# Moving the low halves of the weights from VectorE's queue to GpSimd's in a two-layer encoder

## Chip, core and metric

One Trainium2 chip, one core. The metric is the time of one execution in device microseconds (us); lower is better. The engines are TensorE (PE in the profile, PEld its weight loads), VectorE (DVE), ScalarE (ACT), GpSimd (POOL) and SyncE (SP), which issues most of the DMAs. Each runs its own queue in order, and they are kept in step by semaphores that the kernel counts by hand.

## The reference

256 tokens of width 1024 go through two layers. In each layer:

```
u = rmsnorm(h);  proj = u @ w_in                      # 1024 x 7168
y_conv = silu(layernorm(conv31(a * sigmoid(g)))) @ w_conv_out
y_attn = diff_attention(q, k, v) @ w_attn_out         # 8 heads, two softmaxes each: p0 - lam * p1
h = h + (sigmoid(gc) * y_conv + sigmoid(ga) * y_attn) @ w_out
h = h + cross_attention(rmsnorm(h), rmsnorm(mem))     # w_xq, w_xkv, w_xo, 4 heads
h = h + top-2 mixture of 32 experts (rmsnorm(h))      # w1, w3: 1024 x 512, w2: 512 x 1024
```

All is float32. At the end stands one more rmsnorm.

## The kernel before

**Dense weights in two halves.** TensorE multiplies the dense weights in a faster format with fewer bits (fp32r). To keep the accuracy, each weight tile is split: the high half is the weight rounded to that format, the low half is the weight minus its high half. The activations are split in the same way (operand_split), and a product is three products: high x high, high x low, low x high.

**Slabs and quarters.** The dense weights of a layer arrive as 28 slabs of 2 MB (1024 x 512), in the order of the list SLABS: xk0, a0, g0, a1, g1, q0, ... xo1. SyncE loads them in turn into 2 landing slots of a ring of 6 slots. Each slab has 4 quarters of 128x1024, so a layer has NQ = 112. Of each quarter

- ScalarE copies the landed weights to the high half (`split_to`, L687) and counts up w_hi. It waits first until TensorE has used the quarter four before this one (w_used), since there are SPLITS = 4 split buffers;
- VectorE subtracts: landed minus high gives the low half (`low_to`, L1030), which counts up w_lo. `low_ahead(job)` is a call of `low_to` for all quarters up to four past the last one that the job needs. These calls are spread by hand through VectorE's program;
- TensorE waits for w_hi, does the products with the high half, waits for w_lo and does the products with the low half. In column jobs (`columns`, L1502, L1503, L1507) the weights are the stationary side, 24 matmuls of 256 columns a quarter. In row jobs (`row_jobs`, L1536, L1537, L1542) they are the moving side, 12 matmuls of 512 columns;
- GpSimd holds the bookkeeping: after the fourth quarter of a slab it waits for w_lo and counts up split_out (L610, L611), on which SyncE waits (L547) before it loads the slab after the next into that slot. Near the end of a layer it frees slots for the experts (L616, L618). It computes nothing there. At the third quarter it issues the load of the next memory operand, behind waits for mem_lo and for two stores.

**Order of the stages in a layer.** Memory operand (ScalarE L746, VectorE L1089) and first xk columns; norm; conv and q, k, v projections with rope; attention in 16 steps; then the projections of attention, conv, merge and cross-attention; router; then the experts, 16 pairs whose 12 MB of weights each are streamed through the ring.

**A step of attention.** TensorE: scores of step s+1 (L1644), one quarter of the gate weights in `columns`, values of step s-1 (L1663), and the turn of the mix of step s (L1653). VectorE: row maximum of step s+1 (L1184), one subtraction of a quarter (L1030), reciprocals and a scale (L1199, L1200), the second map scaled (L1201), the mix of both maps (L1205), every other step a copy of gates from PSUM (L1211). ScalarE: one high half (L687), two exponentials (L822), the copy of the turned mix (L827). After the last step VectorE squares and sums the rows (L1217, L1218), forms the variance (L1219), ScalarE takes the root (L839), and VectorE takes its reciprocal (L1222) and scales the rows (L1223), for which TensorE waits before it turns them (L1699).

Of the kernel before, what the change touches and what calls it, by code (L numbers as in the profile page):

```python
# [95 lines left out]
QUARTERS = 4  # L96
# [134 lines left out]
def encoder(nc, consts, x, mem, positions, norm_mix_g, w_in, conv_dw, conv_db, conv_ln_g, conv_ln_b, w_conv_out,  # L231
# [4 lines left out]
    with ExitStack() as ctx:  # L236
# [343 lines left out]
        def _(pool):  # L580
# [15 lines left out]
            with pool.Fori(0, LAYERS) as L:  # L596
# [5 lines left out]
                for k in range(NQ):  # L602

                    if k == SPLITS - 1:

                        pool.wait_ge(mem_lo, 4)
                        pool.wait_ge(st_msto, 16 * LAYERS)
                        pool.dma_start(memT[:], mem_t_dram[L].rearrange("p (c t) -> p c t", c=DC)).then_inc(mt_in, 16)
                    if k % QUARTERS == QUARTERS - 1:
                        pool.wait_ge(w_lo, k + 1)  # L610
                        pool.sem_inc(split_out, 1)  # L611
                    if k == QUARTERS * (len(SLABS) - 1) - 1:

# [342 lines left out]
        def _(dve):  # L956
# [64 lines left out]
            with dve.Fori(0, LAYERS) as L:  # L1021
                ch = Chain(dve, dch)

                low_done = [0]

                def low_to(q):

                    for k in range(low_done[0], min(q, NQ)):
                        dve.wait_ge(w_hi, k + 1)
                        dve.tensor_tensor(split_quarter(k, 1), landed_quarter(k), split_quarter(k, 0).bitcast(F32),  # L1030
                                          ALU.subtract).then_inc(w_lo, 1)
                    low_done[0] = max(low_done[0], q)

                def low_ahead(job):

                    low_to(LAST_QUARTER[job] + SPLITS)

# [54 lines left out]
                low_to(1)  # L1092
                dve.tensor_copy(cur[:, 0:K_WR], pk[:, L, 0:K_WR]).then_inc(cur_ready, 1)
                dve.wait_ge(cur_ready, 1)
                low_to(2)
                norm(0)
                low_to(SPLITS)
                low_ahead("xk.1")
# [3 lines left out]
                def gated(j):  # L1102

                    job, s, half = f"a.{j}", j % 2, j // 2
                    low_ahead(f"g.{j}")
                    dve.wait_ge(sig_ready, j + 1)
                    dve.wait_ge(full[bank(job)], turn(job))
                    dve.tensor_tensor(glu[:, s, half * SLAB:(half + 1) * SLAB], ps[:, bank(job), :],
                                      sg[:, j % 2].rearrange("p c t -> p (c t)"), ALU.mult).then_inc(glu_ready, 1)
                    dve.wait_ge(glu_ready, j + 1)  # L1110
                    dve.sem_inc(free[bank(job)], 1)
# [38 lines left out]
                low_ahead("q.0")  # L1150
# [10 lines left out]
                for j in range(8):  # L1161
                    job = f"q.{j}" if j < 4 else f"k.{j - 4}"
                    dst = (qT if j < 4 else kT)[:, 2 * (j % 4):2 * (j % 4) + 2, :]
                    low_ahead(job)
# [8 lines left out]
                    if j == 2:  # L1173
                        low_ahead("q.3")
                        row_stats()
                    if j == 3:
                        low_ahead("k.0")
                        row_scale()
                for j in range(4):
                    low_ahead(f"v.{j}")  # L1180
# [9 lines left out]
                for s in range(ATTN_STEPS):  # L1190
                    if s + 1 < ATTN_STEPS:
                        row_max(s + 1)
                    low_to(QUARTERS * SLABS.index("gc0") + s + 3)
# [26 lines left out]
                low_to(QUARTERS * SLABS.index("xk1") + 4)  # L1220
# [5 lines left out]
                low_ahead("xk.2")  # L1226
# [5 lines left out]
                low_ahead("xk.3")  # L1232
                low_ahead("ao.1")
# [5 lines left out]
                for j in range(4):  # L1239
                    job = f"ao.{j}"  # L1240
                    low_ahead(job)
# [5 lines left out]
                for j in range(4):  # L1247
                    job = f"co.{j}"
                    low_ahead(job)
# [11 lines left out]
                def add_to_h(kind, base):  # L1261
                    for j in range(4):

                        job, s, half = f"{kind}{j}", j % 2, j // 2
                        low_ahead(job)
# [10 lines left out]
                low_ahead("xv.0")  # L1276
                turned_low("nx", x_s, R_X, DC + 4)
                low_ahead("xv.2")
                for j in range(3):
                    low_ahead(f"xq.{j}")  # L1280
# [25 lines left out]
                low_ahead("xq.3")  # L1306
                low_to(QUARTERS * (len(SLABS) - 1))
# [596 lines left out]
```

## Time and profile before

| | |
|---|---|
| median of 3 runs | 1843.89 us (1843.47 to 1849.21) |
| the profiled execution | 1849.21 us |
| its span, first to last instruction | 1847.5 us |
| mean granted TensorE clock | 0.931 of full |
| bytes moved by DMA | 530.9 MB, 287 GB/s over the span |

The profile is of one execution. Busy times are of an engine's own instructions; matmuls are pipelined, so a matmul's mean time is longer than the distance between two of them. Line numbers (L1030) are those of the kernel before.

### The profile page before, as it was taken

What the parts mean: (1) busy time and instruction counts of PE and PEld (TensorE: products, weight loads), DVE (VectorE), ACT (ScalarE), POOL (GpSimd) and SP (SyncE); (2) the same over time, 40 slices, a digit from 0 to 9 for tenths busy, and PEclk for the clock granted to TensorE, in tenths of its full rate; (3) what the DMA queues carried; (4) which work ended last, traced back from release to release, by engine and by line L of the source; (5) the groups of instructions that cost most, each with busy time, mean ns of one, the idle gap of its engine ahead of it and who ended that gap; (6) DMA issues with size and microseconds to landing.
All of it is one profiled execution on the core that took longest, in us unless ns stands there. A gap on an engine that the chain in (4) does not pass through costs nothing.

```text
span 1847.5 us, 24365 instructions
## 1 busy us (share of the span) xinstructions
PE 1520.0 (82%) x9684; PEld 1026.5 (56%) x9684; DVE 618.7 (33%) x995; ACT 530.9 (29%) x805; POOL 20.8 (1%) x29
## 2 busy tenths in 40 slices
PE   4999989998876777767689999899988777776765
PEld 4778889886432333323267788898853233332322
DVE  5447676644000000000044557675531000000001
ACT  5535555543200000000054355545422000000001
POOL 2000000000000000000000000000000000000000
PEclk9999999999898988889889999999989898888988
DMA  8533334754799999999944243257359999999995
GB/s 273 181 110 137 137 106 169 273 183 185 289 426 423 427 422 425 423 424 425 416 149 157 88 167 137 92 196 269 128 233 396 422 425 422 425 423 425 426 423 238
DMA packets 108258, 530.91 MB, mean 287 GB/s; under 512 B 8025, under 2 KB 8217, under 8 KB 66711
## 3 DMA queue, kind: packets, MB, share of 16 engines
q1 hardware_dynamic: 105152, 523.26, 70.9%
q0 software_dynamic: 1296, 5.33, 0.8%
q10 hardware_dynamic: 1740, 1.37, 0.3%
q8 instruction: 46, 0.75, 0.2%
q14 instruction: 24, 0.19, 0.0%
HBM read 526.79 MB, written 3.15 MB: 287 GB/s over the span
## 4 chain that ended last, share of the span: by engine, by line
PE 55%; DMA 35%; DVE 4%; ACT 2%; issue 1%; ACTq 1%; SPq 1%; DVEq 0%; PEldq 0%; POOL 0%; POOLq 0%
DMA ring<-in_w_dram 35%; PE ps L1866 10%; PE ps L1502 7%; PE ps L1503 6%; PE ps L1507 6%; PE ps L1536 5%; PE ps L1537 5%; PE ps L1542 5%; PE ps L1837 2%; PE ps L1580 1%; PE ps L1821 1%; PE ps L1644 1%; PE ps L1876 1%; PE ps L1663 1%; PE ps L1613 1%
## 5 line engine op out<-in xcount | busy, mean ns | idle before, releaser
L1030 DVE TENSOR_TENSOR weight_split<-ring,weight_split 128x1024 fp32r<-128x1024 f32 x224 | 270.7, 1222 | 153.6 <-ACT weight_split L687 150.8
L687 ACT ACTIVATE weight_split<-ring 128x1024 fp32r<-128x1024 f32 x224 | 235.8, 1059 | 233.9 <-PE ps L1542 104.4
L1837 PE MATMUL ps<-ring,big 128*32 128x512 f32 x2048 | 245.8, 625 | 62.7 <-DMA ring<-in_w_dram 35.6
L1866 PE MATMUL ps<-ring,big 128*32 128x512 f32 x1024 | 175.7, 849 | 118.0 <-DMA ring<-in_w_dram 113.2
L1502 PE MATMUL ps<-operand_split,weight_split 128*128 128x256 f32 x896 | 232.8, 297 | 16.4 <-DVE operand_split L1089 15.7
L1503 PE MATMUL ps<-operand_split,weight_split 128*128 128x256 f32 x896 | 222.3, 285 | 0.0
L1837 PEld LDWEIGHTS ps<-ring,big 128*32 128x32 f32 x2048 | 75.5, 114 | 211.9 <-issue 211.5
L1502 PEld LDWEIGHTS ps<-operand_split,weight_split 128*128 128x128 f32 x896 | 173.7, 194 | 31.3 <-issue 31.2
L1503 PEld LDWEIGHTS ps<-operand_split,weight_split 128*128 128x128 f32 x896 | 173.8, 194 | 3.5 <-issue 3.4
L1866 PEld LDWEIGHTS ps<-ring,big 128*32 128x32 f32 x1024 | 45.2, 149 | 226.1 <-issue 220.3
L915 ACT ACTIVATE big<-ps,cst 128x256 f32<-128x256 f32 x32 | 15.1, 473 | 527.2 <-PE ps L1826 527.2
L1536 PE MATMUL ps<-weight_split,operand_split 128*128 128x512 f32 x384 | 152.9, 398 | 3.4 <-issue 3.4
L1537 PE MATMUL ps<-weight_split,operand_split 128*128 128x512 f32 x384 | 150.5, 392 | 0.0
L1876 PE MATMUL ps<-big 128*128 128x512 f32 x256 | 118.4, 605 | 25.9 <-DVE big L1410 25.9
L1821 PEld LDWEIGHTS ps<-big 128*128 128x128 f32 x1024 | 125.7, 201 | 21.7 <-issue 14.4
L1408 DVE TENSOR_TENSOR big<-big,ps 128x256 f32<-128x256 f32 x32 | 13.5, 421 | 366.2 <-ACT big L923 366.2
L1821 PE MATMUL ps<-big 128*128 128x64 f32 x1024 | 124.6, 283 | 7.2 <-DVE big L1392 7.2
L1507 PE MATMUL ps<-operand_split,weight_split 128*128 128x256 f32 x896 | 127.0, 285 | 0.0
L1507 PEld LDWEIGHTS ps<-operand_split,weight_split 128*128 128x128 f32 x896 | 117.0, 194 | 0.0
L919 ACT ACTIVATE big<-ps 128x512 f32<-128x512 f32 x32 | 33.2, 1038 | 282.4 <-PE ps L1837 282.4
L1410 DVE COPY big<-ps 128x512 f32<-128x512 f32 x32 | 22.1, 692 | 266.7 <-PE ps L1866 266.7
L1542 PE MATMUL ps<-weight_split,operand_split 128*128 128x512 f32 x384 | 103.4, 391 | 0.0
(230 smaller groups left out, 1425.7 us busy)
## 6 DMA issues: line engine op xcount, KB each, us to landing
ring<-in_w_dram SPq DMA_DIRECT2D x248, 1024.0 KB, 17.2
ring<-in_w_dram SPq DMA_DIRECT2D x64, 2048.0 KB, 19.4
ring<-in_w_in_dram SPq DMA_DIRECT2D x28, 2048.0 KB, 7.9
ring<-in_w_xkv_dram SPq DMA_DIRECT2D x8, 2048.0 KB, 8.0
ring<-in_w_attn_out_dram SPq DMA_DIRECT2D x4, 2048.0 KB, 7.9
ring<-in_w_conv_out_dram SPq DMA_DIRECT2D x4, 2048.0 KB, 7.8
ring<-in_w_out_dram SPq DMA_DIRECT2D x4, 2048.0 KB, 8.0
big<-in_w_dram SPq DMA_DIRECT2D x8, 1024.0 KB, 12.8
```

The lines of the kernel that those rows point to most:

```text
L687: act.activation(split_quarter(k, 0), landed_quarter(k), ACT.Copy).then_inc(w_hi, 1)
L1030: dve.tensor_tensor(split_quarter(k, 1), landed_quarter(k), split_quarter(k, 0).bitcast(F32), ALU.subtract).then_inc(w_lo, 1)
L1502: pe.matmul(dst, hi[:, k, :], xs[0][:, k, :], start=(k == 0), stop=False)
L1503: pe.matmul(dst, hi[:, k, :], xs[1][:, k, :], start=False, stop=False)
L1507: last = pe.matmul(dst, lo[:, k, :], xs[0][:, k, :], start=False, stop=(k == DC - 1))
L1536: pe.matmul(dst[s], xh, hi[:, k, :], start=(c == 0 and k == 0), stop=False)
L1537: pe.matmul(dst[s], xl, hi[:, k, :], start=False, stop=False)
L1542: last = pe.matmul(dst[s], xs[0][:, 2 * c + k, s * P:(s + 1) * P], lo[:, k, :], start=False, stop=(c == QUARTERS - 1 and k == 1))
L1821: last = pe.matmul(ps[:, 0, c * 2 * CAP:(c + 1) * 2 * CAP], uN[:, s, c * P:(c + 1) * P], sel[:, s].rearrange("p e s -> p (e s)"), start=(s ...
L1837: last = pe.matmul(ps[CAP * j:CAP * (j + 1), 1, :], xe[:, k, e * CAP:(e + 1) * CAP], pair_slot(j)[:, k, :], start=(k == 0), stop=(k == DC ...
L1866: last = pe.matmul(ps[CAP * j:CAP * (j + 1), 3, :], up_t[:, f, e, :], w[:, f, half * SLAB:(half + 1) * SLAB], start=(f == 0), stop=(f == F ...
L1876: last = pe.matmul(ps[:, 4 + 2 * s + half, :], scat[:, half, s * P:(s + 1) * P], y_sb, start=False, stop=True, skip_group_check=True)
```

## The change

The subtraction that makes the low half goes from VectorE's queue to GpSimd's. GpSimd's loop over the 112 quarters now waits for the high half and subtracts at its head. `low_to`, `low_ahead` and all calls of them are gone from VectorE's program; all else stands as it was.

```diff
@@ gpsimd, in the loop over the layers
                 for k in range(NQ):
+                    pool.wait_ge(w_hi, k + 1)
+                    pool.tensor_tensor(split_quarter(k, 1), landed_quarter(k), split_quarter(k, 0).bitcast(F32),
+                                       ALU.subtract).then_inc(w_lo, 1)
                     if k == SPLITS - 1:
                         pool.wait_ge(mem_lo, 4)
@@ vector
-                low_done = [0]
-                def low_to(q):
-                    for k in range(low_done[0], min(q, NQ)):
-                        dve.wait_ge(w_hi, k + 1)
-                        dve.tensor_tensor(split_quarter(k, 1), landed_quarter(k), split_quarter(k, 0).bitcast(F32),
-                                          ALU.subtract).then_inc(w_lo, 1)
-                    low_done[0] = max(low_done[0], q)
-                def low_ahead(job):
-                    low_to(LAST_QUARTER[job] + SPLITS)
...
                 for s in range(ATTN_STEPS):
                     if s + 1 < ATTN_STEPS:
                         row_max(s + 1)
-                    low_to(QUARTERS * SLABS.index("gc0") + s + 3)
                     dve.wait_ge(exp_ready, 2 * (s + 1))
...
                 dve.tensor_scalar(ssq, ssq, 1.0 / P, LN_EPS, ALU.mult, ALU.add).then_inc(o_var, 1)
-                low_to(QUARTERS * SLABS.index("xk1") + 4)
                 dve.wait_ge(o_root, 1)
```

Some 25 further calls of `low_to` and `low_ahead` go in the same way, among them those between the memory operand and the first norm, ahead of each gated product, in the rope loop and ahead of each merge and each addition to h.

## Rows read from the trace of the kernel before

**Rows 1.** The page: busy time, share of the span and instructions of each engine.

```profile
PE 1520.0 (82%) x9684; PEld 1026.5 (56%) x9684; DVE 618.7 (33%) x995; ACT 530.9 (29%) x805; POOL 20.8 (1%) x29
```

**Rows 2.** Windows, layer 0: length, busy of five engines, clock, DMA share, GB/s.

```profile
195.00:265.00 70.00, 68.40 (x537) 60.80 (x534) 51.49 (x103) 38.97 (x99) 0.00 (x0) 1.00 0.35 121
265.00:280.00 15.00, 10.45 (x74) 10.24 (x75) 12.67 (x11) 8.12 (x11) 0.00 (x0) 0.89 0.35 122
280.00:442.00 162.00, 157.68 (x1002) 143.18 (x1001) 92.86 (x111) 76.43 (x97) 0.00 (x0) 1.00 0.50 178
490.00:927.00 437.00, 318.09 (x2131) 142.11 (x2130) 36.94 (x88) 33.86 (x60) 0.00 (x0) 0.90 1.01 420
```

**Rows 3.** Waits of TensorE, 0 to 470 us: total, times, longest.

```profile
PE ps L1502 <- DVE operand_split L1089: 7.3, 1, 7.3
PE ps L1699 <- DVE big L1223: 4.6, 1, 4.6
...
PE ps L1653 <- DVE work L1205: 1.1, 1, 1.1
```

**Rows 4.** Groups by line: the page, then VectorE 30 to 440 us.

```profile
L1030 DVE TENSOR_TENSOR weight_split<-ring,weight_split 128x1024 fp32r<-128x1024 f32 x224 | 270.7, 1222 | 153.6 <-ACT weight_split L687 150.8
...
L1059 DVE TENSOR_SCALAR big<-h,small 128x1024 f32<-128x1024 f32 x2 | 1.5, 754 | 0.1
```

**Rows 5.** Groups by line of GpSimd, whole span: its only large operation.

```profile
L624 POOL COPY ring<-big 128x2048 f32<-128x2048 f32 x4 | 7.4, 1889 | 882.1 <-PEq L1845 882.1
```

**Rows 6.** ScalarE in order of time, row jobs, then column jobs: start, duration, idle before.

```profile
71.27 1.06 ACT L687 ACTIVATE weight_split<-ring 128x1024 fp32r<-128x1024 f32 x1 [1.66 <-PE ps L1542]
...
301.00 1.06 ACT L687 ACTIVATE weight_split<-ring 128x1024 fp32r<-128x1024 f32 x1 [2.53 <-DMA ring<-in_w_conv_out_dram]
...
317.47 1.06 ACT L687 ACTIVATE weight_split<-ring 128x1024 fp32r<-128x1024 f32 x1 [1.73 <-PE ps L1507]
```

**Rows 7.** A step of attention in order of time: VectorE, ScalarE, TensorE's weight loads.

```profile
231.64 1.22 DVE L1030 TENSOR_TENSOR weight_split<-ring,weight_split 128x1024 fp32r<-128x1024 f32 x1
233.22 0.35 DVE L1201 TENSOR_SCALAR work<-work,small 128x256 f32<-128x256 f32 x1
233.60 0.48 DVE L1205 SCALAR_TENSOR_TENSOR work<-work,small 128x256 f32<-128x256 f32 x1
...
231.02 1.06 ACT L687 ACTIVATE weight_split<-ring 128x1024 fp32r<-128x1024 f32 x1 [0.25 <-PEq L1483]
...
230.28 0.30 PEld L1644 LDWEIGHTS ps<-big 64*128 64x128 f32 x4 [0.17 <-issue]
230.91 0.19 PEld L1502 LDWEIGHTS ps<-operand_split,weight_split 128*128 128x128 f32 x1 [0.33 <-issue]
...
234.22 0.25 PEld L1653 LDWEIGHTS ps<-cst,work 128*128 128x128 f32 x2
234.64 0.30 PEld L1644 LDWEIGHTS ps<-big 64*128 64x128 f32 x4 [0.17 <-issue]
```

**Rows 8.** The end of attention in order of time: VectorE, ScalarE.

```profile
266.21 2.29 DVE L1217 TENSOR_TENSOR big<-big 128x2048 f32<-128x2048 f32 x1 [1.79 <-ACT big L834]
...
270.86 0.17 DVE L1219 TENSOR_SCALAR small<-small 128x16 f32<-128x16 f32 x1
270.94 2.35 DVE L1030 TENSOR_TENSOR weight_split<-ring,weight_split 128x1024 fp32r<-128x1024 f32 x2
...
273.50 2.29 DVE L1223 TENSOR_TENSOR big<-big,small 128x2048 f32<-128x2048 f32 x1
...
266.08 2.00 ACT L687 ACTIVATE weight_split<-ring 128x1024 fp32r<-128x1024 f32 x2
...
271.07 0.22 ACT L839 ACTIVATE small<-small 128x16 f32<-128x16 f32 x1 [1.69 <-DVE small L1219]
```

**Rows 9.** The start of layer 1 in order of time: ScalarE, VectorE.

```profile
933.69 1.06 ACT L687 ACTIVATE weight_split<-ring 128x1024 fp32r<-128x1024 f32 x1
...
935.30 2.50 DVE L1089 TENSOR_TENSOR operand_split<-memT,operand_split 128x512 fp32r<-128x512 f32 x4 [6.38 <-ACT operand_split L746]
```

More of the change, by code:

```diff
@@ L1090, in _ @@
                                       mem_s[0][:, 2 * j:2 * j + 2, :].bitcast(F32), ALU.subtract).then_inc(mem_lo, 1)
-                low_to(1)
                 dve.tensor_copy(cur[:, 0:K_WR], pk[:, L, 0:K_WR]).then_inc(cur_ready, 1)
                 dve.wait_ge(cur_ready, 1)
-                low_to(2)
                 norm(0)
-                low_to(SPLITS)
-                low_ahead("xk.1")
                 turned_low("nm", u_s, R_MIX, 0)
@@ L1104, in gated @@
                     job, s, half = f"a.{j}", j % 2, j // 2
-                    low_ahead(f"g.{j}")
                     dve.wait_ge(sig_ready, j + 1)
@@ L1149, in _ @@
                 products(0)
-                low_ahead("q.0")
                 products(1)
@@ L1163, in _ @@
                     dst = (qT if j < 4 else kT)[:, 2 * (j % 4):2 * (j % 4) + 2, :]
-                    low_ahead(job)
                     dve.wait_ge(qraw_ready, j + 1)
@@ L1173, in _ @@
                     if j == 2:
-                        low_ahead("q.3")
                         row_stats()
                     if j == 3:
-                        low_ahead("k.0")
                         row_scale()
-                for j in range(4):
-                    low_ahead(f"v.{j}")
                 def row_max(s):
@@ L1224, in _ @@
                                   ALU.mult).then_inc(o_norm, 1)
-                low_ahead("xk.2")
                 for j in range(4):
@@ L1230, in _ @@
                     dve.sem_inc(free[bank(f"oT{j}")], 1)
-                low_ahead("xk.3")
-                low_ahead("ao.1")
                 dve.wait_ge(conv_hi_ready, 1)
@@ L1240, in _ @@
                     job = f"ao.{j}"
-                    low_ahead(job)
                     dve.wait_ge(full[bank(job)], turn(job))
@@ L1248, in _ @@
                     job = f"co.{j}"
-                    low_ahead(job)
                     dve.wait_ge(full[bank(job)], turn(job))
@@ L1264, in add_to_h @@
                         job, s, half = f"{kind}{j}", j % 2, j // 2
-                        low_ahead(job)
                         dve.wait_ge(full[bank(job)], turn(job))
@@ L1275, in _ @@
                 norm(1)
-                low_ahead("xv.0")
                 turned_low("nx", x_s, R_X, DC + 4)
-                low_ahead("xv.2")
-                for j in range(3):
-                    low_ahead(f"xq.{j}")
                 def xmax(hd):
@@ L1305, in _ @@
                 xscale(0)
-                low_ahead("xq.3")
-                low_to(QUARTERS * (len(SLABS) - 1))
                 for hd in range(1, XHEADS):
```

## Prediction

> **What bounds the kernel now.** I read the busy line of the page first [rows 1]: TensorE is busy for 82% of the span, VectorE for 33%, ScalarE for 29%, GpSimd for 1%. That is an average over two kinds of stage, so the windows come next [rows 2]. In the dense stages of layer 0 TensorE is busy for 68.4 of 70 us in attention and 157.7 of 162 behind it, at full granted clock, and the DMA share is under a half. Only around the end of attention (265 to 280) is it busy for 10.5 of 15. In the expert stage (490 to 927) the DMA share is 1.01 and TensorE has slack. Layer 1 repeats this. So the dense stages last as long as TensorE's queue does, and the expert stage as long as its weights take to arrive. The change touches only the dense stages. What is gained or lost there moves the expert stage as a whole, because its steady stream begins only behind the dense work.
>
> Next, what TensorE waits for [rows 3]. It never waits for the low half of a weight (L1030), and the waits that concern VectorE in the dense stages are few: 7.3 us at the layer's start for the low half of the memory operand (L1089), 4.6 us for the normed attention rows (L1223), and 1.1 us once for the mixed probabilities (L1205). So the 270.7 us of subtraction that leave VectorE [rows 4] are almost all off the path that sets the end. 135 us per layer of freed VectorE time are worth what they take out of these few chains and no more.
>
> **What the change does, part by part.** It takes 224 subtractions of 128x1024 (112 per layer, 1.22 us each) from VectorE's queue and puts them in GpSimd's, in the same order, each behind the same wait on its high half. GpSimd's queue had held only waits there. The later waits on "weights_low" in that queue become waits for its own work. The signals that free a landing slot, which SP waits for, come after the same subtraction as before.
>
> *Price of the operation on GpSimd.* No row shows a two-input GpSimd operation. The nearest row is its copy of 128x2048 f32, 1.89 us [rows 5]. The subtraction reads just as many elements (twice 1024) and writes half. If both inputs can be read at once, half of that is the lower end, 0.95 us; if its arithmetic costs as much again as its reading, the upper end is 3.78 us. I take 1.9 us, since the count of elements read is the same.
> The Trainium skill (GPSIMD Engine Reference, "Elementwise — side-by-side cycle accounting") gives 4.50 us for a two-input add of 2048 f32, which by halves would be about 2.25 us; by that estimate the sum below would come to about +35 us instead of +25.6. No row here shows such an operation.
>
> *Does GpSimd keep up?* TensorE takes a quarter of a slab every 2.72 us in the row jobs and about every 2.8 in the column jobs, as the duration and the idle time of ScalarE's high halves show (1.06 with 1.66, and 1.06 with 1.73) [rows 6]. 1.9 us fits. The high half of a quarter is made when the quarter four before it has been used, so about three quarters (8 us) ahead of need; 0.7 us more for its low half are hidden by that. The slot of a slab comes free 0.7 us later, so its next DMA starts later too. The one place where ScalarE waits for a landing (2.5 us at 301.0) [rows 6] has the same lead of about two quarters behind it. Cost of these: nothing. Should the lead be gone, they would cost 0.7 us a quarter.
>
> *Attention, the place that decides.* One step takes 4.36 us [rows 7]: TensorE's score loads start at 230.28 and again at 234.64. VectorE's chain in it is the row maximum, the subtraction (231.64, 1.22), three small operations, a 128x256 scale (L1201, 233.22) and the 128x256 mix (L1205, 233.60 to 234.08). TensorE turns the mix at 234.22. TensorE's queue is full up to that point, so the chain ends only 0.14 us before it is needed. Taking the subtraction out lets the chain end at about 232.95. That gains nothing, because TensorE is still busy till 234.22.
> The other side: GpSimd now works beside L1201 and L1205. ScalarE's high half ends at 232.08, and GpSimd's subtraction starts just behind it. L1201 would run from 232.09 to 232.44, and L1205 would be ready at 232.47. Both have all their inputs in SBUF, and so has the GpSimd operation. Whether two such operations run side by side no row shows. Lower bound: they do, cost 0. Upper bound: one waits for the other's end. What hints at a shared path is that VectorE's one-input scale of 128x1024 in SBUF takes 0.75 us, and the two-input subtraction of that size 1.22 [rows 4]: the one-input form seems to use both of VectorE's ways into SBUF, and the two-input form needs both. If one of these ways is also GpSimd's, its operation runs from about 232.44 (behind L1201) to 234.34, L1205 to 234.82, and with the same 0.14 us of signalling TensorE turns the mix at 234.96 instead of 234.22: 0.74 us late, in each step, because the next scores, and with them the next row maximum, stand behind the turn. The subtraction is in 15 of 16 steps: 11.1 us per layer, 22.2 us in all. I take this end.
> The Trainium skill (SBUF — State Buffer, "Who interferes with whom") states this as a rule: a VectorE operation in a two-port mode, or with two SBUF inputs against a GpSimd operation that reads SBUF, fully blocks or is blocked until the other one ends. The trace of before has no moment in which the two engines compute together, so it neither agrees nor disagrees.
>
> *The end of attention* [rows 8]. Before L1223 stand two subtractions (270.94, 2.35 us). Their absence frees up to 1.85 us, because the root it needs is there at 271.29, and VectorE came out of the subtractions at 273.29, with the reciprocal and L1223 still to do. If the engines exclude each other, it goes the other way: L1217 (two inputs, 266.21 to 268.50) holds GpSimd back, whose two subtractions then run to 272.3. The small variance operation, ready at 270.86, waits for that. The third subtraction takes 272.55 to 274.45, and L1223 ends near 276.75 instead of 275.79: 1.0 us late per layer, 2.0 in all.
>
> *The layer's start* [rows 9]. In layer 1 the first high half is ready at 934.75, and GpSimd would subtract until 936.65. L1089, for which TensorE waits, is ready at 935.30. With exclusion it is 1.35 us late. In layer 0 GpSimd still issues its first DMAs at that time; nothing is charged.
>
> *Other VectorE operations* with two SBUF inputs (rope, merge, the conv low half) can be pushed back by up to 1.9 us each. TensorE works on jobs of 5 us or more in the meantime: nothing, and the extra load on GpSimd there goes into the lead of 8 us.
>
> **Sum.** 22.2 + 2.0 + 1.35 = 25.6 us. The profiled execution took 1849.2 us (span 1847.5), so 1874.8 on its scale. The median of the runs is 1843.9, 5.3 lower, so I forecast 1869.5.
>
> **Rivals.**
> *Side by side.* The two engines do not hold each other up, or L1205 gets in before GpSimd: it is ready at 232.47, and GpSimd need only be 0.4 us slow to start behind a high half that ends at 232.08. That margin is thin, and it decides this case. Attention stays at 4.36 us a step, and the end of attention gives 1.85 us per layer: -3.7, or 1840, which a measurement can't tell from no change (0.3%, 5.5 us). If the mix escapes only in part of the steps, it lies between this and the forecast.
> *VectorE set the step (faster).* Its ring (maximum, subtraction, mix, turn, scores, maximum again) is 4.36 us long too, with only 0.14 us of slack. If TensorE's load gaps of 0.17 and 0.33 us in a step hide a wait for it, removing the subtraction shortens the step by up to 0.5 us: 15 us over 30 steps, with the end of attention -18.7, or 1825. It decides if L1205 ends after TensorE arrives at the turn. The rows speak against it: the gaps stand before the scores and columns, not before the turn (L1653), and the wait for L1205 comes once, 1.1 us [rows 3].
> *GpSimd can't keep pace (much slower).* The point is an operation above 2.7 us. At 3.0 us with 0.1 of waking, the 48 row quarters of a layer lose 0.38 each (18), the 49 column quarters outside attention 0.3 (15), and 15 attention steps 1.84 (28), with 3 more at start and end: 64 per layer, 128 in all, 1972. At 3.78 us it would be beyond 2100.
>
> **How the numbers follow.** Exclusion with the mix blocked: 0.57, from 1852 (an operation near 1.5 us, or some steps escaping) to 1890 (an operation near 2.5). Side by side or escaping: 0.28. VectorE set the step: 0.05. GpSimd too slow: 0.10. The range runs from 1838 to 1892; it leaves out the last two. Faster than 0.3%: 0.06; within 0.3%: 0.27; slower: 0.67.
>
> **What would show it.** L1030's successor on GpSimd: its duration (1.9 expected; over 2.7 means the pace case) and 224 of them, with VectorE's busy time near 350 us unless stretched. In attention: the step in 195 to 265 at 5.1 us instead of 4.36, L1205 starting or stretched to the end of a GpSimd operation, and TensorE waiting for L1205 in 15 steps per layer. The window 265 to 280: L1223 later, not earlier. L1089 of layer 1 later by 1 us or more. The row and column jobs unchanged at 2.7 and 2.8 us a quarter. The forecast is wrong if L1201 and L1205 run beside GpSimd undisturbed, or if GpSimd starts more than 0.4 us behind the high half.

## The result and the profile after

The change makes the kernel slower by 2.9%: a median of 1899.55 us (1897.85 to 1901.55, 4 runs) against 1844.91 us (1843.47 to 1849.21, 4 runs) for the kernel before on the same chip, a ratio of 1.0292 [1.0271, 1.0315]. The forecast was 1869.5 us with a range to 1892. The sign was right and the size was not: 54.6 us were lost where 25.6 had been summed, and the time lies outside the range. The profiled spans, 1902.2 against 1847.5 us, give the same difference, 54.7. (The profiled execution of after took 1904.22 us and is not among its four runs.)

First the page of the kernel after: its busy line, which answers to [rows 1], the subtraction's group, which answers to [rows 4], and the chain of work that ended last by engine.

```profile
PE 1536.9 (81%) x9684; PEld 1035.4 (54%) x9684; DVE 486.7 (26%) x771; ACT 530.8 (28%) x805; POOL 578.4 (30%) x253
...
PE 47%; DMA 34%; DVE 13%; issue 3%; ACT 2%; ACTq 1%; SPq 1%; DVEq 0%; PEldq 0%; POOL 0%; POOLq 0%
...
L605 POOL TENSOR_TENSOR weight_split<-ring,weight_split 128x1024 fp32r<-128x1024 f32 x224 | 557.5, 2502 | 304.7 <-ACT weight_split L690 299.1
```

All 224 subtractions are on GpSimd (now L605), and GpSimd is nowhere in the chain that set the end: it is VectorE that holds 13% of it, against 4% before. VectorE's busy time should have fallen from 618.7 by the 270.7 us of L1030 [rows 4] to 348.0. It is 486.7. Nearly all of the other 139 us are not work but instructions that are held up: the profile counts an instruction that is blocked as busy, only longer than its kind needs. Of single subtractions the shortest took 2341 ns and the median one 2402. The mean of 2502 holds their own waiting too.

Next, what TensorE waits for, 0 to 500 us, total, times, longest. It answers to [rows 3].

```profile
PE ps L1466 <- DVE operand_split L1078: 10.7, 2, 7.3
PE ps L1617 <- DVE work L1182: 8.2, 15, 1.1
PE ps L1500 <- DVE operand_split L1230: 7.0, 2, 5.3
PE ps L1663 <- DVE big L1199: 4.8, 1, 4.8
```

L1078 is the memory low half (was L1089), L1182 the mix (was L1205), L1199 the scaling of the attention rows (was L1223). L1230 is new in this list: it is the low half of a merged tile (was L1259), the operand of w_out's row jobs. No line of TensorE waits for L605.

To see where the time went, I lined up the starts of TensorE's stages in both traces and took the difference at each. The table gives what each stretch added to it, in us.

| stretch | layer 0 | layer 1 | predicted, per layer |
|---|---|---|---|
| start, to the first row jobs | +4.3 | +3.9 | 0 and 1.35 |
| first row jobs and q, k, v | +2.1 | +0.6 | 0 |
| attention | +10.2 | +10.1 | +11.1 |
| attention to merge (o rows, conv) | +1.3 | +0.2 | +1.0 |
| merge, until w_out's row jobs are done | +10.0 | +9.5 | 0 |
| cross-attention | -0.8 | -0.9 | 0 |
| router and experts | +1.8 | +1.6 | 0 |

**Attention** went as forecast. The step in order of time, VectorE and then GpSimd, answers to [rows 7].

```profile
212.40 0.69 DVE L1162 TENSOR_REDUCE small<-ps 128x2 f32<-128x512 f32 x1 [0.57 <-PE ps L1608]
...
213.45 0.35 DVE L1178 TENSOR_SCALAR work<-work,small 128x256 f32<-128x256 f32 x1
213.84 2.49 DVE L1182 SCALAR_TENSOR_TENSOR work<-work,small 128x256 f32<-128x256 f32 x1
217.50 0.69 DVE L1162 TENSOR_REDUCE small<-ps 128x2 f32<-128x512 f32 x1 [1.17 <-PE ps L1608]
...
218.55 2.26 DVE L1178 TENSOR_SCALAR work<-work,small 128x256 f32<-128x256 f32 x1
220.84 0.48 DVE L1182 SCALAR_TENSOR_TENSOR work<-work,small 128x256 f32<-128x256 f32 x1
```

```profile
213.53 2.52 POOL L605 TENSOR_TENSOR weight_split<-ring,weight_split 128x1024 fp32r<-128x1024 f32 x1 [2.58 <-ACT weight_split L690]
218.27 2.39 POOL L605 TENSOR_TENSOR weight_split<-ring,weight_split 128x1024 fp32r<-128x1024 f32 x1 [2.22 <-ACT weight_split L690]
```

In the first of these steps the mix takes 2.49 us instead of 0.48, in the second the scale ahead of it takes 2.26 instead of 0.35. In each layer 14 steps are hit, 11 at the mix and 3 at the scale. Which of the two is hit depends on who was first. At 213.53 the scale is running, GpSimd follows it, and the mix waits for GpSimd. At 218.27 GpSimd is already running when the scale comes. Both ends are alike: VectorE's operation ends 0.2 to 0.3 us behind GpSimd's. Below, an operation of VectorE that GpSimd can hold up in this way is called exclusive. The first step takes 5.10 us (212.40 to 217.50), the second 5.00 (217.50 to 222.50), instead of 4.36.
The Trainium skill (SBUF — State Buffer, "Who interferes with whom") says that VectorE and GpSimd share one pair of ways into SBUF as an exclusive lock: who issues first has it for the whole instruction. The trace agrees, with 0.48 stretched to 2.49 us behind a GpSimd operation of 2.4.

**The end of attention** answers to [rows 8]: VectorE in order of time, then GpSimd.

```profile
283.13 2.29 DVE L1194 TENSOR_TENSOR big<-big 128x2048 f32<-128x2048 f32 x1 [1.79 <-ACT big L837]
285.46 2.29 DVE L1195 TENSOR_REDUCE small<-big 128x16 f32<-128x2048 f32 x1
287.78 2.26 DVE L1196 TENSOR_SCALAR small<-small 128x16 f32<-128x16 f32 x1
```

```profile
284.12 5.88 POOL L605 TENSOR_TENSOR weight_split<-ring,weight_split 128x1024 fp32r<-128x1024 f32 x2 [7.15 <-ACT weight_split L690]
```

GpSimd's pair is held back by the square (L1194) and runs until 290.00. A variance operation of 16 columns, 0.17 us of work, waits for it until 290.04. The reduction between them, with a single large input, keeps its 2.29 us. So the place the two subtractions had left was filled again.

**The layer's start** answers to [rows 9]: layer 1, VectorE and then GpSimd.

```profile
965.00 6.41 DVE L1078 TENSOR_TENSOR operand_split<-memT,operand_split 128x512 fp32r<-128x512 f32 x4 [6.85 <-ACT operand_split L749]
```

```profile
964.53 2.35 POOL L605 TENSOR_TENSOR weight_split<-ring,weight_split 128x1024 fp32r<-128x1024 f32 x1 [2.93 <-ACT weight_split L690]
967.54 2.71 POOL L605 TENSOR_TENSOR weight_split<-ring,weight_split 128x1024 fp32r<-128x1024 f32 x1 [0.67 <-ACT weight_split L690]
```

The four operations of L1078 took 2.50 us together and now take 6.41. I had let only the first of them wait, once. There is a second GpSimd operation between the first and the last of them. In layer 0, where I had charged nothing, they take 7.11 us. There the first three keep their length, and the fourth waits for two subtractions in a row (L1078 alone, 30 to 42 us, then GpSimd in order of time):

```profile
L1078 DVE TENSOR_TENSOR operand_split<-memT,operand_split x4: 687/692/5301, 31.7 to 33.5; 128x512 fp32r<-128x512 f32 x4
```

```profile
33.56 4.69 POOL L605 TENSOR_TENSOR weight_split<-ring,weight_split 128x1024 fp32r<-128x1024 f32 x2
```

The three numbers are the shortest, the median and the longest in ns. The fourth is recorded from 33.51 us, 0.05 ahead of GpSimd, and still comes second, and GpSimd's next subtraction is let in ahead of it too. So recorded starts this close do not tell who is first at the shared path, and one operation can lose twice.

**The merge stage**, which I had put at nothing. First one job of VectorE in the kernel before (its rows stand in no group ahead of the prediction), then one job and the start of the next in the kernel after, then GpSimd there.

```profile
320.35 0.69 DVE L1252 TENSOR_TENSOR big<-ps,big 128x512 f32<-128x512 f32 x1 [0.56 <-PE ps L1507]
321.19 0.69 DVE L1256 TENSOR_TENSOR operand_split<-big 128x512 fp32r<-128x512 f32 x1
321.80 0.68 DVE L1257 TENSOR_TENSOR big<-big 128x512 f32<-128x512 f32 x1
322.52 0.69 DVE L1259 TENSOR_TENSOR operand_split<-big,operand_split 128x512 fp32r<-128x512 f32 x1
...
326.11 0.69 DVE L1252 TENSOR_TENSOR big<-ps,big 128x512 f32<-128x512 f32 x1 [0.50 <-PE ps L1507]
```

```profile
340.18 0.68 DVE L1223 TENSOR_TENSOR big<-ps,big 128x512 f32<-128x512 f32 x1
341.01 2.07 DVE L1227 TENSOR_TENSOR operand_split<-big 128x512 fp32r<-128x512 f32 x1
343.00 2.90 DVE L1228 TENSOR_TENSOR big<-big 128x512 f32<-128x512 f32 x1
345.94 2.78 DVE L1230 TENSOR_TENSOR operand_split<-big,operand_split 128x512 fp32r<-128x512 f32 x1
348.64 0.68 DVE L1223 TENSOR_TENSOR big<-ps,big 128x512 f32<-128x512 f32 x1
```

```profile
334.25 11.10 POOL L605 TENSOR_TENSOR weight_split<-ring,weight_split 128x1024 fp32r<-128x1024 f32 x4 [0.18 <-POOL weight_split L605]
```

Each job has three operations in a row with both inputs in SBUF. Each of them waits for a subtraction to end: 0.69 us become 2.07 to 2.90. The first operation (L1223) reads one input from PSUM and keeps its 0.68. A job takes 8.46 us (340.18 to 348.64) instead of 5.76. TensorE can give a job in 5.76, so the lateness adds up over four jobs, and TensorE's row jobs wait for the last ones (7.0 us of the 10.0 that layer 0 loses here). The windows of the kernel after show it (length, busy time of PE, PEld, DVE, ACT, POOL, clock, DMA share, GB/s).

```profile
349.00:360.00 11.00, 9.27 (x45) 7.41 (x44) 10.67 (x7) 3.18 (x3) 10.82 (x5) 1.00 0.50 168
360.00:370.00 10.00, 4.69 (x13) 3.52 (x12) 5.41 (x2) 1.06 (x1) 4.89 (x2) 0.69 0.43 164
```

VectorE and GpSimd are both "busy" for nearly all of 349 to 360, and TensorE runs out of work. Then, with TensorE busy for 4.69 of 10 us, the granted clock of that stretch is 0.69 of full, and its first work behind the wait, from 364 to 370, runs at 0.50.

### The profile page after: what moved, and what is told of

It is laid out like the page before. It is cut to its first block, busy times and chain, and to the rows that moved or that the text cites. A ratio compares the mean times of both kernels' runs of the same rounds, so it can differ in the third digit from the quotient of the medians.

```text
span 1902.2 us, 24369 instructions
## 1 busy us (share of the span) xinstructions
PE 1536.9 (81%) x9684; PEld 1035.4 (54%) x9684; DVE 486.7 (26%) x771; ACT 530.8 (28%) x805; POOL 578.4 (30%) x253
## 4 chain that ended last, share of the span: by engine, by line
PE 47%; DMA 34%; DVE 13%; issue 3%; ACT 2%; ACTq 1%; SPq 1%; DVEq 0%; PEldq 0%; POOL 0%; POOLq 0%
DMA ring<-in_w_dram 34%; PE ps L1830 9%; PE ps L1500 4%; PE ps L1501 4%; PE ps L1471 4%; PE ps L1466 4%; PE ps L1506 4%; PE ps L1467 4%; DVE work L1182 3%; PE ps L1801 2%; PE ps L1544 1%; DVE big L1228 1%; DVE work L1178 1%; DVE operand_split L1230 1%; PE ps L1785 1%
## 5 line engine op out<-in xcount | busy, mean ns | idle before, releaser
L605 POOL TENSOR_TENSOR weight_split<-ring,weight_split 128x1024 fp32r<-128x1024 f32 x224 | 557.5, 2502 | 304.7 <-ACT weight_split L690 299.1
L1500 PE MATMUL ps<-weight_split,operand_split 128*128 128x512 f32 x384 | 156.3, 407 | 17.4 <-DVE operand_split L1230 14.1
L1501 PE MATMUL ps<-weight_split,operand_split 128*128 128x512 f32 x384 | 153.5, 400 | 0.0
L1785 PEld LDWEIGHTS ps<-big 128*128 128x128 f32 x1024 | 125.7, 201 | 22.2 <-issue 14.3
## 6 DMA issues: line engine op xcount, KB each, us to landing
ring<-in_w_dram SPq DMA_DIRECT2D x64, 2048.0 KB, 19.5
```

Of the source, the lines that this page charges most:

```text
L605: pool.tensor_tensor(split_quarter(k, 1), landed_quarter(k), split_quarter(k, 0).bitcast(F32), ALU.subtract).then_inc(w_lo, 1)
L1500: pe.matmul(dst[s], xh, hi[:, k, :], start=(c == 0 and k == 0), stop=False)
L1501: pe.matmul(dst[s], xl, hi[:, k, :], start=False, stop=False)
L1785: last = pe.matmul(ps[:, 0, c * 2 * CAP:(c + 1) * 2 * CAP], uN[:, s, c * P:(c + 1) * P], sel[:, s].rearrange("p e s -> p (e s)"), start=(s ...
```

## Experiments

The theory after the result: nearly all of the loss comes from exclusion at the three chains above (attention, start, merge), and neither GpSimd's 2.4 us nor the wait of TensorE for a low half costs anything. The rival was that a 2.4 us operation makes the weights themselves late (pace, landing slots), with the stretched VectorE operations a side effect. The two are told apart by leaving every subtraction on GpSimd and only choosing its moment.

**One place at a time.** GpSimd waits until VectorE's exclusive operation of that step is done, and subtracts then.

order_attn:

```diff
+                    gc = QUARTERS * SLABS.index("gc0")
+                    if gc + 3 <= k < gc + ATTN_STEPS + 2:
+                        pool.wait_ge(a_ready, k - gc - 1)
                     pool.wait_ge(w_hi, k + 1)
```

> All 224 subtractions stay on GpSimd; in attention each of the 15 waits until VectorE's mix (L1182 of the changed kernel) of the same step is done, so it runs in a part of the step in which VectorE has no operation with its inputs in SBUF. Exclusion theory: the attention step goes from 5.07 back to 4.36 us, the mix from 2.49 back to 0.48, and 15 steps x 0.71 x 2 layers = 21 us come back: about 1878. Rival, the low halves are late because GpSimd takes 2.4 us for each: waiting makes them later still, so the time stays at 1899 or rises.

order_merge:

```diff
+                    co = LAST_QUARTER["co.0"] + SPLITS
+                    if co <= k < co + 8:
+                        pool.wait_ge(merged_ready, (k - co) // 2 + 1)
                     pool.wait_ge(w_hi, k + 1)
```

> All subtractions on GpSimd; 8 of them, in the merge stage, wait until VectorE's three merge operations (L1227, L1228, L1230) of a job are done. Exclusion theory: a merge job goes from 8.46 us to under 7, TensorE no longer waits 7.0 us for L1230 ahead of the wo jobs and its granted clock does not fall there; the stage between the co and the nx transposes gives back most of its 10.0 and 9.5 us: about -17, 1882. It may keep 1 or 2 us, since three merge operations and two subtractions (2.1 + 4.8 us) are more than a job of 5.76 us. Rival, late low halves: no gain.

order_start:

```diff
+                    if k == 0:
+                        pool.wait_ge(mem_lo, 4)
                     pool.wait_ge(w_hi, k + 1)
```

> All subtractions on GpSimd; the first of each layer waits until VectorE's four memory subtractions (L1078) are done. Exclusion theory: L1078 falls from 7.1 and 6.4 us to 2.5; the first low half is ready 0.6 us after TensorE wants it; of the 4.3 + 1.6 us (layer 0) and 3.9 us (layer 1) lost at the start about 1 us stays in each layer: about -7, 1892. Rival, late low halves: the first low half is later, and the start gets slower.

| | median, us | ratio to before, 95% | profiled span |
|---|---|---|---|
| after | 1899.55 | 1.0292 [1.0271, 1.0315] | 1902.2 |
| order_attn | 1882.30 | 1.0179 [1.0150, 1.0209] | 1879.8 |
| order_merge | 1883.98 | 1.0175 [1.0139, 1.0211] | 1882.1 |
| order_start | 1896.99 | 1.0253 [1.0222, 1.0284] | 1896.1 |

The last three have before at 1850.04 us on their chip, so the ratios are the fair comparison. They give back 1.1%, 1.2% and 0.4%, some 21, 22 and 7 us; by the spans it is 22.4, 20.1 and 6.1. Attention and merge are well outside the intervals. The start alone overlaps with no gain (1.0284 against 1.0271), and one span does not settle 6 us either, since those of before on that chip run from 1841.9 to 1852.5. Its size rests on the starts of the stages, which lose 2.0 us in layer 0 and nothing in layer 1 up to the first row jobs where after lost 4.3 and 3.9, and on TensorE's wait for the memory low half, which in layer 0 is 7.3 us once, as in [rows 3], where after had a second one of 3.4. By the same starts, order_attn leaves +0.2 us in each layer from attention to the turn of the rows, and order_merge +1.2 in each merge stage. In order_attn the mix in the steps of attention, then GpSimd beside it:

```profile
214.05 0.49 DVE L1185 SCALAR_TENSOR_TENSOR work<-work,small 128x256 f32<-128x256 f32 x1
...
218.40 0.48 DVE L1185 SCALAR_TENSOR_TENSOR work<-work,small 128x256 f32<-128x256 f32 x1
```

```profile
214.68 2.37 POOL L608 TENSOR_TENSOR weight_split<-ring,weight_split 128x1024 fp32r<-128x1024 f32 x1 [1.98 <-DVE work L1185]
```

The operation still takes 2.37 us and the step is 4.35 us again (214.05 to 218.40). Only its moment has changed. In order_merge the exclusion is not gone but thinned out, VectorE in order of time:

```profile
352.49 2.34 DVE L1230 TENSOR_TENSOR operand_split<-big 128x512 fp32r<-128x512 f32 x1
354.76 2.88 DVE L1231 TENSOR_TENSOR big<-big 128x512 f32<-128x512 f32 x1
357.68 0.69 DVE L1233 TENSOR_TENSOR operand_split<-big,operand_split 128x512 fp32r<-128x512 f32 x1
```

Two operations of a job still meet one of its two subtractions each, the third does not. The wait of TensorE for L1233 is gone from the list.

**All places together.** order_all has the three edits, and one for the first quarter behind attention:

```diff
+                    if k == QUARTERS * SLABS.index("xk1") + 2:
+                        pool.wait_ge(o_norm, 1)
```

> The three orders together, and at the end of attention GpSimd's third last subtraction and what follows wait until VectorE has scaled the rows (L1199). All 224 subtractions still take GpSimd 2.4 us. Exclusion theory: what was lost comes back, and the end of attention gives 1.85 us per layer: 1843 plus 2 for the start minus 3.7, plus up to 4 for what is left of the rope and merge conflicts: 1842 to 1848, no measurable difference from the kernel before. Rival, GpSimd's slowness: still far above 1860.

Measured: 1849.59 us (1847.56 to 1854.77, 10 runs) against 1850.04 (1843.61 to 1854.17, 13 runs), ratio 1.0002 [0.9985, 1.0019]. The whole loss of 2.9% is gone, with all of the work still on GpSimd, though only 25 of the 112 subtractions of a layer are ordered. VectorE's busy time is still 414.6 us where 348.0 is work, so some 60 us of blocking are left, in places where it costs nothing measurable. Its group by line, and one of its waits of TensorE from 0 to 500 us:

```profile
L615 POOL TENSOR_TENSOR weight_split<-ring,weight_split 128x1024 fp32r<-128x1024 f32 x224 | 544.9, 2448 | 265.2 <-ACT weight_split L700 152.5 <-DVE work L1192 70.8 <-DVE big L1209 18.5
```

```profile
PE ps L1673 <- DVE big L1209: 2.7, 1, 2.7
```

The rival is out: 224 operations of 2.4 us cost nothing measurable. (Over the whole execution TensorE waits for L615 four times, 1.9 us in all, since the ordered subtractions come later.) The wait for the normed rows is 2.7 us instead of 4.6 [rows 3], the 1.9 us per layer that the forecast had reckoned for that place without exclusion. They are lost again elsewhere: the first row jobs of layer 0 are 1.6 us slower than before, and w_out's stage 1.3. In the first of these the granted clock between 52 and 57 us is 0.66 of full, where before had 1.00. Why the clock falls in that place no run here says.

**Is the end of attention worth anything by itself?** late_low is the kernel before, with the two subtractions ahead of the root left for later; everything stays on VectorE.

```diff
                 dve.tensor_scalar(ssq, ssq, 1.0 / P, LN_EPS, ALU.mult, ALU.add).then_inc(o_var, 1)
-                low_to(QUARTERS * SLABS.index("xk1") + 4)
                 dve.wait_ge(o_root, 1)
```

> The kernel before, all subtractions on VectorE, but the two that stand before the scaling of the attention rows (L1223) go behind it. By the reading of the end of attention, 1.85 us per layer: -3.7, about 0.2% faster, at the edge of what can be told. If VectorE's root had been what it waited for, no change.

Measured: ratio 0.9995 [0.9981, 1.0008], 1847.63 us (12 runs) against 1848.51 (17 runs): no difference. VectorE in order of time shows why.

```profile
271.36 2.29 DVE L1222 TENSOR_TENSOR big<-big,small 128x2048 f32<-128x2048 f32 x1
273.56 3.49 DVE L1030 TENSOR_TENSOR weight_split<-ring,weight_split 128x1024 fp32r<-128x1024 f32 x3
276.97 2.54 DVE L1074 SCALAR_TENSOR_TENSOR operand_split<-ps,cur,operand_split 128x512 fp32r<-128x512 f32 x3
```

The scaling of the rows starts 2.1 us earlier than in [rows 8] (0.25 of it was there before the change of order), and TensorE turns the rows 2.1 us earlier. But the low halves of the turned rows (L1074), which TensorE needs next, now stand behind three subtractions, and TensorE's columns start only 1.2 us earlier. A subtraction that is pushed past one place lands at the next; to be out of both it has to leave VectorE's queue. The rest is lost to the granted clock, right behind that start:

```profile
278.00:282.00 4.00, 4.00 (x20) 4.00 (x21) 3.34 (x4) 0.00 (x0) 0.00 (x0) 0.52 1.01 368
```

TensorE is busy throughout, at a mean clock of 0.52 of full, behind 15 us in which it was busy for 10.2. Before had 0.94 from 279 to 282, behind 14 us with 9.5 busy. Late_low comes out of it 0.4 us behind. Why the clock is low there in one kernel and not in the other is not shown.

**Which GpSimd operations exclude which of VectorE's?** Three kernels, with one run each, replace the low half of the 15 quarters of attention (which is thus left out), and nothing else of the kernel after.

copy_attn copies the landed quarter (one input to read):

```diff
-                    pool.tensor_tensor(split_quarter(k, 1), landed_quarter(k), split_quarter(k, 0).bitcast(F32), ...
+                        pool.tensor_copy(split_quarter(k, 1), landed_quarter(k)).then_inc(w_lo, 1)
```

> The changed kernel, but in the 15 attention steps GpSimd copies the landed quarter into the low half (one input, 128x1024) instead of subtracting; the low halves of these quarters are thus left out. The copy should take about 0.95 us (half of 1.89). Exclusion by any GpSimd operation that reads SBUF: the mix (L1182) is stretched to the end of the copy, by some 0.6 us, from 0.48 to about 1.1, which ends before TensorE wants it: step back to 4.36 us. Exclusion only between two-input operations: the mix stays at 0.48.

fill_attn writes zeros (nothing to read):

```diff
+                        pool.memset(split_quarter(k, 1).bitcast(F32), 0.0).then_inc(w_lo, 1)
```

> As the copy run, but GpSimd fills the low half with zeros (it only writes, about 0.9 us); the low halves of these quarters are left out. If what the engines share is the way by which the second input is read, the mix (L1182, two inputs in SBUF) stays at 0.48 us. If it is a lock on any access, it is stretched as under the copy.

fill_early does the same, but starts behind the row maximum, so as to meet the scale:

```diff
+                        pool.wait_ge(w_used, k - SPLITS + 1)
+                        pool.wait_ge(nm_ready, min(k - gc - 0, ATTN_STEPS))
+                        pool.memset(split_quarter(k, 1).bitcast(F32), 0.0).then_inc(w_lo, 1)
+                        pool.wait_ge(w_hi, k + 1)
```

> As the fill run, but the fill is released by the row maximum and so runs from about 0.1 us behind it for 0.9 us, across the start of L1178 (one input, runs at two elements a cycle). If this form also uses the shared way for writing, L1178 is stretched from 0.35 to about 0.8 us; if only reading is shared with a write-only operation left free, it stays at 0.35.

Measured: 1883.38, 1884.39 and 1877.58 us in one run each. That is near order_attn's 1882.30; single runs do not rank them, and the answer is in the rows. copy_attn, VectorE, then GpSimd:

```profile
234.28 0.89 DVE L1183 TENSOR_SCALAR work<-work,small 128x256 f32<-128x256 f32 x1
...
239.02 1.14 DVE L1187 SCALAR_TENSOR_TENSOR work<-work,small 128x256 f32<-128x256 f32 x1
```

```profile
233.98 1.04 POOL L607 CAST weight_split<-ring 128x1024 fp32r<-128x1024 f32 x1 [2.80 <-ACT weight_split L695]
238.70 1.19 POOL L607 CAST weight_split<-ring 128x1024 fp32r<-128x1024 f32 x1 [3.68 <-ACT weight_split L695]
```

fill_attn, VectorE, then GpSimd:

```profile
227.08 0.48 DVE L1187 SCALAR_TENSOR_TENSOR work<-work,small 128x256 f32<-128x256 f32 x1
...
231.05 1.16 DVE L1183 TENSOR_SCALAR work<-work,small 128x256 f32<-128x256 f32 x1
```

```profile
226.88 1.06 POOL L607 MEMSET weight_split<- 128x1024 f32 x1 [3.52 <-ACT weight_split L695]
231.11 0.95 POOL L607 MEMSET weight_split<- 128x1024 f32 x1 [3.17 <-ACT weight_split L695]
```

The copy, with one input, excludes the mix just as the subtraction does: 0.48 becomes 1.14. But it blocks it for 0.66 us and not for 2.0, and the step is back at 4.35 us. (Where the copy starts 0.3 us ahead of the scale, the scale takes 0.89.) That fits the step's slack: with the subtraction gone VectorE's chain would end at 232.95 and was needed 1.1 us later, so a block of 0.7 is hidden. What costs is how long the block is, not that there is one.
The fill, which reads nothing, tells the two VectorE forms apart. The two-input mix runs in the midst of a fill at its full speed: 227.08 to 227.56, while the fill runs until 227.94. In six of the 30 steps the two meet in this way, and the mix never takes more than 0.49 us. The one-input scale is held up by the same fill, 0.35 to 1.16 us when it is recorded 0.06 us ahead of the fill, and 0.79 when the fill is 0.3 us ahead. In fill_early, where the fill is ahead by 0.2 us in every step, it is 0.86 to 0.89 in each.
The Trainium skill (SBUF — State Buffer, "Who interferes with whom") makes this same difference: two SBUF inputs against GpSimd's reads only, the two-port forms against any GpSimd operation. The traces agree, with 0.48 us undisturbed for the first and 0.35 stretched to 1.16 for the second beside a fill of 0.95 to 1.06.

**Only attention on GpSimd.** attn_only is the kernel before with quarters 47 to 61 on GpSimd, in no chosen order, and the rest on VectorE.

```diff
+ON_POOL = set(range(47, 62))
@@ gpsimd, in the loop over the quarters
+                    if k in ON_POOL:
+                        if k - 1 not in ON_POOL:
+                            pool.wait_ge(w_lo, k)
+                        pool.wait_ge(w_hi, k + 1)
+                        pool.tensor_tensor(split_quarter(k, 1), landed_quarter(k), split_quarter(k, 0).bitcast(F32),
+                                           ALU.subtract).then_inc(w_lo, 1)
@@ vector, low_to
+                        if k in ON_POOL:
+                            continue
+                        if k - 1 in ON_POOL:
+                            dve.wait_ge(w_lo, k)
```

> The kernel before with only the 15 subtractions of the attention steps on GpSimd, not ordered behind the mix. Exclusion: 15 x 0.73 us per layer, 20 to 22 us in all, the whole rest of the kernel unchanged: 1.011 to 1.012. If the loss in attention needed the rest of GpSimd's load (a queue that is late), nothing.

Measured: 1864.93 us (4 runs) against 1848.99 (17 runs), ratio 1.0077 [1.0047, 1.0106], span 1863.6 us or 16 more than before. That is below what I expected. The stage starts say where it differs. Attention costs 10.2 us in each layer, as in the kernel after. But the first row jobs of layer 1 take 43.4 us instead of 45.9: there the granted clock is 1.00 where the profiled execution of before had 0.93. Another 1.7 us come back just ahead of them (1.00 from 951 to 966, against 0.84 in before from 936 to 956). Why the clock differs is not shown. So the price of the mechanism is confirmed by the starts of the stages, and a total can be off it by several us of clock.

**A version that uses the places found.** hybrid leaves GpSimd only those quarters that were meant to help VectorE by going and to meet none of its exclusive operations on the path: 62 to 70, behind the scaling of the rows, and 105 to 107.

```diff
+ON_POOL = set(range(62, 71)) | set(range(105, 108))
...
+                        if k == 62:
+                            pool.wait_ge(o_norm, 1)
```

> The kernel before with 12 of the 112 subtractions of a layer on GpSimd: quarters 62 to 70 (behind the scaling of the attention rows, L1223) and 105 to 107 (cross-attention). Where VectorE stands ahead of TensorE's wait and GpSimd's operations run beside VectorE operations that take their data from PSUM, they cost nothing: the run with all orders gained 3.0 us per layer between the last values matmul and the conv jobs, and 0.8 in cross-attention. Expected 7.6 us less than before, ratio 0.996. Rival: the gain is given back later, as in the run that only moved the two subtractions on VectorE: ratio 1.000.

Measured: 1843.89 us (1837.57 to 1848.01, 12 runs) against 1848.99 (1843.98 to 1855.17, 17 runs), ratio 0.9963 [0.9947, 0.9979]. It is the only version faster than before, by 0.4%, with 5 us between the medians. VectorE at the end of attention, and GpSimd:

```profile
271.54 2.29 DVE L1236 TENSOR_TENSOR big<-big,small 128x2048 f32<-128x2048 f32 x1
275.31 1.65 DVE L1087 SCALAR_TENSOR_TENSOR operand_split<-ps,cur,operand_split 128x512 fp32r<-128x512 f32 x2 [1.47 <-ACT operand_split L853]
```

```profile
273.98 4.71 POOL L611 TENSOR_TENSOR weight_split<-ring,weight_split 128x1024 fp32r<-128x1024 f32 x2 [234.84 <-DVE big L1236]
```

Here the turned rows' low halves start at 275.31, not behind three subtractions at 276.97. They read one input from PSUM, so GpSimd's work from 273.98 on does not hold them up. In layer 0 TensorE is 1.9 us ahead of before when it turns the rows and 2.9 us when its columns start, of which 1.0 goes at a granted clock of 0.55 from 276 to 279. Cross-attention adds 0.8, and 1.1 us are left at the layer's end. The profiled execution, the slowest of the twelve, is only 1.2 us shorter than that of before, so its rows show where the gain is made, and not its full size.

## Why the prediction was wrong, by its own steps

- *The bound of the dense stages, and that freed VectorE time is worth little.* Right: 271 us left VectorE, and with the exclusion ordered off the path (order_all) the time is that of before.
- *Price of the operation, taken as 1.9 us.* Measured 2.40 (2.34 at least). It lay between the bounds of 0.95 and 3.78, a quarter above the copy's row that I had taken. For the pace this mis-sizing matters little: at 2.4 us GpSimd keeps up with a quarter every 2.72 us, as forecast. In the exclusion terms it counts, as the next points show.
  The estimate of 2.25 from the Trainium skill (GPSIMD Engine Reference, "Elementwise — side-by-side cycle accounting") was closer than mine. The sum that I gave for it, about 35, is off: my own terms with 2.25 make 32.7, 4.0 and 1.7, or 38.
- *Pace, lead and landing slots at nothing.* Right: no wait of TensorE for L605, and order_all at 1.0002.
- *Attention, 22.2 us.* Right in mechanism: steps of 5.1 and 5.0 us where 5.1 was written, 15 waits for the mix per layer, and order_attn gives them back. That the size fits too, 20.3 measured, is luck. That GpSimd starts in time to win is shown too: at 213.53, 0.08 us behind the high half. The margin of 0.4 us which was to decide did not come into play. But errors cancelled in it. The operation is 0.5 us longer than I took, which in the same working makes 1.24 us a step and 37 in all. On the other side GpSimd is held up for 0.2 us behind its high half and not 0.36, the mix ends 0.3 us behind it and not 0.48, and TensorE's turn begins 0.06 us behind the mix and not 0.14. In 3 of 14 steps GpSimd starts 0.3 us ahead of the scale, which then takes the block in place of the mix.
- *The end of attention, 2.0 us.* Mechanism right (the variance operation waits 2.1 us), size too high: up to the turn of the rows it was +0.2 us in each layer. The third subtraction, which I had put ahead of L1199, came behind it (291.63 against 290.61). In layer 0 another 1.1 follows before the merge, at a granted clock of 0.50 from 296 to 299, where before had 0.94; in layer 1 it does not.
- *The layer's start, 1.35 us.* The mechanism was right and the term mis-sized: it measured +8.2 in both layers together, of which order_start gives back 6 to 7. I let one wait for one operation happen, in one layer. But L1089 is four operations in a row, and a second subtraction gets in ahead of the last. In layer 0 I argued from GpSimd's DMA issues that it would not be there; it was, at 33.56 us.
- *"Other VectorE operations ... can be pushed back by up to 1.9 us each. TensorE works on jobs of 5 us or more in the meantime: nothing."* **This is the step that failed.** The merge stage measured 19.5 us, more than a third of the loss, and order_merge gives back 17 of it there. The sentence prices each operation alone against a job of 5 us. Three in a row, each waiting for a subtraction to end, make a job of 8.46 us, above the 5.76 in which TensorE delivers a job, and then the lateness grows with each job. The trace of before had the numbers for a warning: in the 5.76 us of a job stand three exclusive operations of 0.69 us and two subtractions. If they exclude each other, that is 6.9 us of work at 2.4 us a subtraction, and 5.9 even at my 1.9. As an estimate, if each of the three meets a subtraction of 1.9, the job takes 0.68 + 3 x (0.69 + 1.9) = 8.4 us.
- *The rivals.* Side by side fell with the stretched mix. "VectorE set the step" fell with order_attn: the subtraction is gone from VectorE's ring there, and the step is still 4.35 us. "GpSimd too slow" fell with the 2.40 us.
- The remainder, +2.1 in the first row jobs of layer 0, +0.6 in those of layer 1 and +3.4 in router and experts over both layers, was in no term. In layer 0, 1.6 of it is lost at the start of the row jobs, where TensorE's granted clock is 0.61 from 56 to 59 us against 1.00 before. Of the rest no experiment speaks.

## What to carry to other kernels

When work moves to an engine that shares a path with the old one, list every operation of the old engine that can be excluded and count those that stand in a row: a chain of n short exclusive operations beside a full GpSimd queue can cost n long ones, and it must fit into the time in which the bounding engine delivers its jobs. What costs is the moment and the length of the block, not the load: the same 224 operations cost 54.6 us unordered, and nothing measurable when those that meet a chain on the path, 25 of 112 in a layer, wait for the semaphore of the exclusive operation. And look in the profile for instructions that are longer than their kind's shortest, since a blocked instruction is counted as busy.

## What the runs showed of the hardware that I had not expected

- An operation of 16 columns with one input (0.17 us) can be blocked for nearly a whole GpSimd operation: 2.26 us. The reduction of 128x2048 just ahead of it keeps its 2.29 us beside the same pair.
- A VectorE operation that is recorded 0.05 us ahead of GpSimd's can wait for two of them in a row: 5.30 us instead of 0.69.
- A GpSimd subtraction of 128x1024 takes 2.40 us, its copy to the same format 1.04, its fill 0.95: the second input more than doubles the time.
- A fill by GpSimd leaves the two-input mix alone (0.48 us) and holds up the one-input scale (0.35 to as much as 1.16 us). The form that looks lighter is the one that suffers.
- TensorE's granted clock fell where its work ran out: 0.69 of full from 360 to 370 us, busy for 4.69 of 10, after 1.00 in the 11 us before. Of the 10.0 us that this stage lost in layer 0, 2.3 were lost at work, at 0.50 of full from 364 to 370, and in order_merge, where the wait is gone, so is this. So a stall can cost more than its own length.
